# Decoder step: 32-slot expert blocks in four column parts, a w_down read in 8 KB runs, a ring of four experts, and state updates spread over the projections

**Profile.** How to read it: one execution, slowest core, us unless ns; L and a number is a source line. 1 busy time by engine, 2 the same in 40 slices (tenths; PEclk the granted TensorE clock), 3 DMA queues, 4 the chain that set the end, 5 groups by cost and what they waited for, 6 DMA issues and landing times.

```text
span 851.8 us, 12509 instructions
## 1 busy us (share of the span) xinstructions
PE 776.1 (91%) x4888; PEld 603.4 (71%) x4888; DVE 381.9 (45%) x750; ACT 275.8 (32%) x513; POOL 75.5 (9%) x100
## 2 busy tenths in 40 slices
PE   6799999999999989999999978899988888887994
PEld 3789889798689788899999856755544444444872
DVE  3649423655394655594447457412111111113433
ACT  5444533132022132542434352322221112224332
POOL 3000040030020120100000151000000000000211
PEclk9999999999699999999999996999999999999997
DMA  9452425453443453445544157299999999997001
GB/s 282 138 149 75 124 58 146 160 175 105 155 148 100 161 192 105 163 152 150 149 148 148 50 200 294 99 362 416 417 417 418 418 418 416 417 418 294 1 0 62
DMA packets 76112, 176.74 MB, mean 207 GB/s; under 512 B 6227, under 2 KB 51635, under 8 KB 67876
## 3 DMA queue, kind: packets, MB, share of 16 engines
q1 hardware_dynamic: 70612, 155.99, 50.6%
q0 software_dynamic: 5456, 20.15, 6.6%
HBM read 165.15 MB, written 10.97 MB: 207 GB/s over the span
## 4 chain that ended last, share of the span: by engine, by line
PE 67%; DMA 16%; DVE 9%; ACT 4%; issue 1%; SPq 0%; POOL 0%; DVEq 0%; ACTq 0%
DMA egu<-in_w_up_dram 15%; PE bank L558 9%; PE bank L559 9%; PE bank L560 9%; PE bank L859 8%; PE bank L969 4%; PE bank L712 3%; PE bank L870 2%; ACT w_hi L1020 2%; DVE w_lo L1444 2%; PE bank L830 2%; PE bank L651 2%; PE bank L949 1%; PE bank L718 1%; PE bank L627 1%
## 5 line engine op out<-in xcount | busy, mean ns | idle before, releaser
L1444 DVE TENSOR_TENSOR w_lo<-wring,w_hi 128x1024 fp32r<-128x1024 f32 x84 | 102.6, 1225 | 134.6 <-ACT w_hi L1020 134.3
L558 PE MATMUL bank<-h_hi,w_hi 128*128 128x320 f32 x448 | 140.3, 313 | 10.9 <-DVE w_lo L1444 5.8
L1020 ACT ACTIVATE w_hi<-wring 128x1024 fp32r<-128x1024 f32 x84 | 88.5, 1057 | 171.3 <-PE bank L560 163.9
L859 PE MATMUL bank<-egu,xb 128*64 128x256 f32 x1024 | 119.3, 386 | 26.3 <-DMA egu<-in_w_up_dram 23.2
L559 PE MATMUL bank<-h_lo,w_hi 128*128 128x320 f32 x448 | 141.2, 315 | 0.0
L560 PE MATMUL bank<-h_hi,w_lo 128*128 128x320 f32 x448 | 139.7, 312 | 0.0
L859 PEld LDWEIGHTS bank<-egu,xb 128*64 128x64 f32 x1024 | 74.2, 138 | 62.2 <-issue 30.7
L558 PEld LDWEIGHTS bank<-h_hi,w_hi 128*128 128x128 f32 x448 | 86.3, 193 | 15.1 <-issue 7.4
L560 PEld LDWEIGHTS bank<-h_hi,w_lo 128*128 128x128 f32 x448 | 85.9, 192 | 0.0
L559 PEld LDWEIGHTS bank<-h_lo,w_hi 128*128 128x128 f32 x448 | 85.9, 192 | 0.1
L870 PE MATMUL bank<-ed,eh 128*64 128x512 f32 x256 | 62.0, 604 | 0.0
(11 more groups left out here) (393 smaller groups left out, 1261.1 us busy)
## 6 DMA issues: line engine op xcount, KB each, us to landing
wring<-in_w_in_dram SPq DMA_DIRECT2D x32, 1024.0 KB, 5.6
egu<-in_w_gate_dram SPq DMA_DIRECT2D x32, 1024.0 KB, 16.1
egu<-in_w_up_dram SPq DMA_DIRECT2D x32, 1024.0 KB, 18.2
ed<-in_w_down_dram SPq DMA_DIRECT2D x32, 1024.0 KB, 18.7
cbuf<-in_state_mlstm_C_dram POOLq DMA_DIRECT2D x4, 2048.0 KB, 8.3
out_dram<-cbuf POOLq DMA_DIRECT2D x4, 2048.0 KB, 8.5
wring<-in_w_sout_dram SPq DMA_DIRECT2D x4, 1024.0 KB, 5.2
wring<-in_w_a_dram SPq DMA_DIRECT2D x4, 1024.0 KB, 5.2
```

What stands on the lines that cost most here:

```text
L558: pe.matmul(bk[:, 0:T], w[:, k, 0, :], hi[:, k, 0:T], start=(k == 0), stop=False)
L859: last = pe.matmul(b_gu[s][j * CAP:(j + 1) * CAP, 0:FE], xb[:, s, k, :], egu[s][:, :, k, j * P:(j + 1) * P], start=(k == 0), stop=(k == KD ...
L1020: last = act.activation(hi[:, :, c, :], w[:, :, c * P:c * P + P], ACT.Copy)
L1444: last = dve.tensor_tensor(lo[:, :, a], w[:, :, a], hi[:, :, c, :].bitcast(F32), ALU.subtract)
```

**Timings so far.**

- time, median of 3 runs: 852.67 us (851.63 to 852.73)
- profiled execution, its own time: 853.85 us
- its span in the profile: 851.8 us
- TensorE busy: 776.1 us (91%)
- VectorE / ScalarE busy: 381.9 / 275.8 us
- read from HBM: 165.15 MB
- chain that ended last: PE 67%, DMA 16%, DVE 9%, ACT 4%

**Computes.**

```python
h = rms_norm(x, g_mix)
xm, v, o_pre, i_pre, f_pre, s_b, s_c, s_x, gate_a, gate_b = jnp.split(h @ w_in, points, axis=-1)
# mLSTM, per head (4 heads, head dim 256), state C of 256 x 256 per sequence:
num = w_inter[..., None] * einsum('bhtd,bhde->bhte', q, c) + einsum('bhts,bhse->bhte', s, vh)
c_new = decay[..., None, None] * c + einsum('bhsd,bhse->bhde', wk, vh)
n_new = decay[..., None] * n + sum(wk, axis=2)
# short convolution
u, sconv_new = causal_depthwise_conv(s_c * s_x, sconv_buf, w_sconv)
y_b = (s_b * u) @ w_sout
x = x + (sigmoid(gate_a) * y_a + sigmoid(gate_b) * y_b) @ w_o
# experts: w_gate, w_up (32, 1024, 256), w_down (32, 256, 1024)
for e in range(32):
    he = silu(hf @ w_gate[e]) * (hf @ w_up[e])
    out = out + combine[:, e:e + 1] * (he @ w_down[e])
```

**Patch.**

- The block of an expert is 32 slots instead of 64. gate and up run in four column parts of 32 with 128 moving columns each, instead of two of 64 with 256; down in four parts of 256 columns instead of two of 512. The tiles between them shrink to 64 columns, the turns of the result from four transposes to two. Experts with more than 32 tokens now take additional blocks.
- w_down is read with two neighbouring rows per partition (8 KB in one piece), where it was read as two rows 128 apart (4 KB each); the columns of gate and up are taken with stride 2 to match.
- The ring holds four experts. The fourth place lies in memory that the earlier stage uses, and is first loaded once the last tile of `pp` is computed.
- The new states of a head are computed between the tiles of the following projection, in pairs of sequences: two matmuls with 32 rows each, in rows 0 to 31 and 32 to 63 of the array and into two banks, instead of one with 64 rows of which all but 8 are zeroed. They are stored and loaded in two halves.
- The taps of the short convolution are taken tile by tile, the first by ScalarE, instead of in one piece by VectorE. The rows of k for head h + 2 are computed among these tiles too.

```diff
@@ -46,18 +46,21 @@
 PLE = 256
 EPS = 1e-6
 NEG = -1e30
-CAP = 64
+CAP = 32
+FQ = FE // 4
 WIDE = 96
 PAIRS = 2 * T
 SLOTS = PAIRS + CAP
 ST = PAIRS // P
 JX = -(-T // CAP) - 1
 MAXB = PAIRS // (CAP + 1)
-RING = 3
+RING = 4
+SPARE = 3
 FIRST = RING + E % RING
 WR = 3
 QC = D // 4
 ACC = 3
+PAIR = (0, 2, 1, 3)
...
+        for s in range(RING - 1):
             egu[s] = new(f"egu{s}", [P, 2, KD, FE])
             ed[s] = new(f"ed{s}", [P, 2, D])
+        egu[3] = at("egu3", [P, 2, KD, FE], plan["hT"][0])
+        ed[3] = at("ed3", [P, 2, D], plan["egu3"][1])
...
             moved(sp, ("wo", KD - 1))
             sp.wait_ge(stored, 16 * 6)
             sp.wait_ge(tailn_stored, 32)
-            sp.wait_ge(c_stored, 16 * H)
+            for i in range(2):
+                sp.wait_ge(c_stored[i], 16 * H)
             sp.wait_ge(cp_stored, 16 * H)
...
             for e in range(RING):
+                if e == RING - 1:
+                    sp.wait_ge(acc_full, index[("pp", KD - 1)] + 1)
                 load_gu(e, slot(e), gu_landed[slot(e)])
                 load_d(e, slot(e), d_landed[slot(e)])
 
 
...
-            with sp.Fori(0, (E - FIRST) // RING) as i:
+            rounds = (E - RING - 1) // RING
+            with sp.Fori(0, rounds) as i:
                 for j in range(RING):
                     s = slot(j + 1)
-                    sp.wait_ge(gu_full, 3 * i + (j + 2))
-                    load_gu(3 * i + (RING + j + 1), s, gu_landed[s])
-                    sp.wait_ge(y_full, 3 * i + (j + 1))
-                    load_d(3 * i + (RING + j), slot(j), d_landed[slot(j)])
-            sp.wait_ge(gu_full, E - RING)
-            load_gu(E - 1, slot(E - 1), gu_landed[slot(E - 1)])
-            for e in (E - 2, E - 1):
+                    sp.wait_ge(gu_full, RING * i + (j + 2))
+                    load_gu(RING * i + (RING + j + 1), s, gu_landed[s])
+                    sp.wait_ge(y_full, RING * i + (j + 1))
+                    load_d(RING * i + (RING + j), slot(j), d_landed[slot(j)])
+            for e in range(RING * rounds + RING, E):
+                if e + 1 < E:
+                    sp.wait_ge(gu_full, e + 2 - RING)
+                    load_gu(e + 1, slot(e + 1), gu_landed[slot(e + 1)])
                 sp.wait_ge(y_full, e + 1 - RING)
                 load_d(e, slot(e), d_landed[slot(e)])
...
@@ -703,15 +727,22 @@
                     last = pe.matmul(b_num[c][:, TP:TP + WIDE], zs[:, c * P:c * P + P], perm[:, :], start=False, stop=True, skip_group_check=True)
                 last.then_inc(pv_full, 1)
 
-            def states(h):
-
-                pe.wait_ge(wk_ready, h + 1)
-                for b in range(NB):
-                    def mms(bk):
-                        for d in range(2):
-                            last = pe.matmul(bk[:, d * DH:(d + 1) * DH], wkm[:, b, d:DH:2], vn[0:NS, 2, h * DH:(h + 1) * DH], start=True, stop=True)
-                        return last
-                    fill(("C", h, b), mms)
+            def c_pair(h, i):
+
+                if i == 0:
+                    pe.wait_ge(wk_ready, h + 1)
+                    pe.wait_ge(hm_ready, h + 1)
+                else:
+                    pe.wait_ge(c_taken, NB * h + 2 * i)
+                b = PAIR[i]
+                for d in range(2):
+                    for r in range(2):
+                        q = slice(32 * r, 32 * r + 32)
+                        last = pe.matmul(b_num[r][:, d * DH:(d + 1) * DH], wkm[q, b, d:DH:2], vn[q, 2, h * DH:(h + 1) * DH], start=True, stop=True)
+                last.then_inc(c_full, 1)
+
...
+            def state_part(h):
+
+                def part(m):
+                    if m < 4:
+                        c_pair(h, m)
+                    elif m == 4:
+                        prompt_state(h)
+                    elif m == 5 and h + 2 < H:
+                        kn_rows(h + 2)
+                return part if h >= 0 else None
...
@@ -742,17 +785,17 @@
                 fill(("to", j), mms)
             scores(0)
             qk(1)
+            kn_rows(1)
             for h in range(H):
-                linear(MID[h][0], h_hi, h_lo, tiles=range(KD - 1))
+                linear(MID[h][0], h_hi, h_lo, tiles=range(KD - 1), after=state_part(h - 1))
                 pv(h)
                 linear(MID[h][0], h_hi, h_lo, tiles=(KD - 1,))
-                states(h)
+                if h + 2 < H:
+                    qk(h + 2)
                 head_sums(h)
                 if h + 1 < H:
                     scores(h + 1)
-                if h + 2 < H:
-                    qk(h + 2)
-            linear("o", h_hi, h_lo)
+            linear("o", h_hi, h_lo, after=state_part(H - 1))
             for j in range(2):
                 if j == 0:
...
                 for k in range(KD):
-                    for j in range(2):
-                        last = pe.matmul(b_gu[s][j * CAP:(j + 1) * CAP, 0:FE], xb[:, s, k, :], egu[s][:, :, k, j * P:(j + 1) * P],
+                    for j in range(4):
+                        a, q = divmod(j, 2)
+                        last = pe.matmul(b_gu[s][j * CAP:(j + 1) * CAP, 0:2 * FQ], xb[:, s, k, :], egu[s][:, :, k, P * a + q:P * a + P:2],
                                          start=(k == 0), stop=(k == KD - 1))
                 return last
 
             def turn_h(s):
-                return pe.transpose(b_ht[:, 0:P], sg[:, s, :], ident[:, :])
+                for a in (0, FQ):
+                    last = pe.matmul(b_ht[a:a + FQ, 0:FQ], sg[:, s, :], ident[:, a:a + FQ], start=True, stop=True)
+                return last
 
             def down(s):
 
                 for j in range(2):
-                    for c in range(2):
-                        last = pe.matmul(b_y[c * CAP:(c + 1) * CAP, :], eh[:, s, j * CAP:(j + 1) * CAP], ed[s][:, j, c * 512:(c + 1) * 512],
+                    for c in range(4):
+                        last = pe.matmul(b_y[c * CAP:(c + 1) * CAP, 0:QC], eh[:, s, j * CAP:(j + 1) * CAP], ed[s][:, j, c * QC:(c + 1) * QC],
                                          start=(j == 0), stop=(j == 1))
                 return last
 
             def turn_y():
-                for q in range(4):
+                for q in range(2):
                     last = pe.transpose(b_yt[:, q * P:(q + 1) * P], yb[:, q * P:(q + 1) * P], ident[:, :])
                 return last
...
                 with pe.Fori(0, extra) as i:
                     pe.wait_ge(xb_landed, 48 * i + 48)
                     pe.wait_ge(xb_xb, i + 1)
-                    gate_up(1).then_inc(xb_gu, 1)
+                    gate_up(SPARE).then_inc(xb_gu, 1)
...
@@ -1085,9 +1131,25 @@
                     r, c = divmod(n, 2)
                     f = ("qk", h, n)
                     take(f, ((kT if r else qT)[:, p, c, :], wide(f)), scale=1.0 if r else DH ** -0.5)
+
+            def take_kn(h):
                 for i, (t0, n) in enumerate(TILES):
                     f = ("kn", h, i)
-                    take(f, (kn[0:n, p, i, :], acc(f)[0:n, 0:DH]))
+                    take(f, (kn[0:n, h % 2, i, :], acc(f)[0:n, 0:DH]))
+
+            def take_states(h, m):
+
+                if h >= 0 and m == 4:
+                    if h:
+                        act.wait_ge(cp_stored, 16 * h)
+                    take(("Cp", h), (cpn[:, :, :].rearrange("p a b -> p (a b)"), acc(("Cp", h))[:, :]))
+                if h >= 0 and m == 5 and h + 2 < H:
+                    take_kn(h + 2)
+
+            def first_tap(m):
+
+                act.wait_ge(cxe_ready, m + 1)
+                act.activation(uT[:, m, :], cxe[:, m, 0:UE - 2], ACT.Copy, scale=cols[:, m, R_SCW:R_SCW + 1]).then_inc(u_first, 1)
 
             def exps(h):
...
+
+                return a[:, i:NB:2, :]
+
+            def c_rows(a, h):
+                return a[0, :, h].rearrange("b (p d) e -> p b (d e)", p=P)
+
             def load_c(h):
-                pool.dma_start(cbuf_rows, I["state_mlstm_C"][0, :, h].rearrange("b (p d) e -> p b (d e)", p=P)).then_inc(c_landed, 16)
+                for i in range(2):
+                    if h:
+                        pool.wait_ge(c_stored[i], 16 * h)
+                    pool.dma_start(half(cbuf_rows, i), half(c_rows(I["state_mlstm_C"], h), i)).then_inc(c_landed, 16)
 
             load_wqk(0)
             pool.wait_ge(acc_full, index[("x", KD - 1)] + 1)
...
@@ -1349,20 +1427,20 @@
                 moved(pool, ("kn", h, 2))
                 if h:
                     pool.wait_ge(acc_full, index[("n", h - 1)] + 1)
-                pool.tensor_tensor(wkm[:, :, :], kn[0:NS, p, 2:3, :].to_broadcast([NS, NB, DH]),
-                                   wsel[:, h, :].unsqueeze(2).to_broadcast([NS, NB, DH]), ALU.mult)
+                pool.tensor_tensor(wkm[:, :, :], kn[0:NS, p, 2:3, :].to_broadcast([NS, 4, DH]),
+                                   wsel4[:, h, :].unsqueeze(2).to_broadcast([NS, 4, DH]), ALU.mult)
                 for i in range(2):
```

(126 more changed lines are left out.)

102 lines of the change are left out of this document (60 added, 42 removed).

**Forecast.** TensorE was taken to bound the kernel up to 500 us, DMA in the experts. From 852.7 us, 22 for the heads and 17 for the experts were subtracted, giving 813.7, stated as 814; range 802 to 832 in 8 of 10 cases.

**Outcome.** New time over old: 0.9666, so faster.

The changed kernel takes 823.93 us, median of 4 runs (823.21 to 826.08), against 852.7 us (851.63 to 854.04): ratio 0.9666, 95% interval 0.9643 to 0.9689, 28.8 us less. The profiled execution, the slowest of the four, took 826.08 us with a span of 824.3 us, so the two traces lie 27.5 us apart (851.8 to 824.3).

What follows compares the result with a forecast made beforehand.

Steps and rivals of the forecast that it cites:

- A fourth expert fills 7.5 us of idle queue: Start of the experts, 520 to 560 us: a fourth ring place lets one more expert load in idle DMA time, 7.5 us.
- Halving TensorE's work doesn't shorten a DMA-bound stretch, but places are released earlier at its start (8 us) and the tail is 2 us shorter: Experts: gate and up take about 2 us instead of 3.7, freeing places earlier, about 8 us; last expert's tail 2 us shorter.
- 8 KB runs count as nothing: Expert loads of w_down: no gain, since gate and up already come in such runs and the rate doesn't change between them.
- The sum of the expert stage, 17 us: Experts: fourth ring place, earlier release of places and shorter last tail together, taken as 17 us less.
- The heads gain 22 us: Heads: state matmuls 21 us less, spread taps about 3 back, new waits 2 against; about 22 us gained.
- State matmuls, 21 us less: Heads: 35.0 us for 64 products become 14 in 32 pairs at about 430 ns, if the two row parts overlap.
- Taps and waits for VectorE, 3 us less: Heads: taps keep VectorE busy 4.96 us in 5 while TensorE loses 1.6; spreading them gives back about 3 us.
- New waits, 2 us: Heads: allowance of 2 us for waits the change adds, set against the gains of states and taps.
- The low clock in the second head's states goes away: Heads: state matmuls' 35.0 us put partly down to clock 0.50 in their second round; no separate size given.
- The rival, additional blocks: Expert routing: each block past 32 tokens reloads 7.5 us, chain about 6; one gives 828, three about 870; slower 0.04 overall.
- The danger that the clock falls in a half idle TensorE: TensorE, half idle: a falling clock as a lesser danger than extra expert blocks, some 8 us; no chance of its own.

**Why the prediction was right, and where it was wrong.**

The forecast was 814 us, 802 to 832; 823.9 was measured. The sign and the range held. The expert stage came out near its size, in part by luck; the heads brought about half of what was put down.

**Main cause.** 28.8 us went away, 27.5 between the two traces: 18.2 in the expert stage and 10.7 ahead of it, in the heads, with 1.4 lost behind. The expert stage is bound by DMA, and what shortened it most was less idle time of the queue at its start. From the first load to the last down matmul it went from 276.6 to 258.4 us; in four windows of 10 us, from 31 us after the first load on, the queue moved 13.2 MB instead of 7.8, which is 12.8 us at 422 GB/s. In steps, each from a kernel with one more part taken back: blocks of 64 slots instead of 32, 7.2 us more (265.6); then a ring of three instead of four, 7.3 more (272.9); then all that is left of the old expert code, the 4 KB runs above all, 3.7 more (276.6). In times, the kernel with only the ring of three took 7.3 us more than the changed one, and the one with only the blocks of 64 took 9.0 us more. The split between the stages is less sure in the times than in the traces: with the new experts and the heads as before the kernel took 837.87 us, by the ratios 14.4 us less than the kernel before and 14.1 more than the changed one, each with an interval of 4 to 5 us either way.

**"A fourth expert fills 7.5 us of idle queue": right.** With three places the queue moved 38 GB/s in the 10 us where it moved 320 with four, and the kernel took 7.3 us more.

**"Halving TensorE's work doesn't shorten a DMA-bound stretch, but places are released earlier at its start (8 us) and the tail is 2 us shorter": right in kind, a little large.** The blocks of 32 are worth 7.2 us of stage where 10 were put down for both. The gate and up matmuls of one expert take 2.0 us in four parts and 3.7 in two, both at a granted clock of 1.00. Over the whole stage, with the clock at 0.81, they took 2.7, and TensorE's waits for weights rose from 23.2 to 62.3 us: most of the work saved was turned into waiting. Only until the queue is full (about 550 us), and behind the last transfer, did it bring time. The Trainium skill, TensorEngine Tiling (Array Packing), "Theoretical Speedup", gives up to 2x for a dimension of 64 or less and up to 4x for 32 or less. This trace agrees: 3.7 against 2.0 us is a factor of 1.85 of the possible 2 between the two. The Trainium skill, on the same page, "Instruction Overhead", warns not to take the factor from a dimension that is already small; no run here tests that.

**"8 KB runs count as nothing": too small.** The steady rate was 418 GB/s with w_down in 4 KB runs and 422 with 8 KB, all else equal, and the stage was 3.1 us shorter with 8 KB. The sign that the rate did not change between gate, up and down in the windows of before was no evidence, since a window of 10 us and more mixes all three. In the whole time the effect is not separable (824.09 us with 4 KB runs against 823.93). The Trainium skill, DMA: Bandwidth & Descriptors, "Why small descriptors are slow (HBM only)", names a fixed cost of about 3 cycles per packet with 32-byte beats; as an estimate by that page, 3 in 131 cycles for 4 KB against 3 in 259 for 8 KB, on a third of the bytes, is 0.4%, while 1% was measured.

**The sum of the expert stage, 17 us against 18.2 measured: partly luck.** The fourth place and the smaller blocks, for which the 17 were put down, brought 14.5; the 8 KB runs and the layout, put at nothing, made up the rest.

**"The heads gain 22 us": too large; 10.7 by the first expert load of the traces.** Ahead of it TensorE was busy 15.7 us less, where 21 were put down, and idle 5.0 us more, where 1 less was put down (3 given back, 2 for new waits).
- State matmuls, 21 us less: they went from 35.0 to 18.2 us, 16.8 less; all other matmuls together rose by 1.1. The row parts do overlap: four products in pairs take 1.14 us, where four took 1.86 in the old form at the full clock (16 products in 7.45 us, in the first head). But 0.86 was put down for them: a pair was put at about 430 ns, the mean duration of one record of before, and took 570. Of the 16.8 us about 5 are the clock: the old group took 12.6 us in the second head, most of it at 0.50, against 7.45 in the first.
- Taps and waits for VectorE, 3 us less: more, since the waits of the tile matmuls for the low parts in the heads (4.9 us) and of the old state matmuls (2.7 us) are gone.
- New waits, 2 us: this is the term that failed. 11.8 us came. States in one block behind the last tile had stood between ScalarE's squares and the column sums that read them; once they moved between the tiles of the next projection, TensorE waited 6.7 us in four waits for the squares. Two waits of the k rows for a free bank are 3.5 us, a wait of q and k for one 0.8, and a wait for the next head's state, stored and loaded again, 0.8. With the 7.6 us that are gone, this leaves 4.2 of the 5.0 us of added idle time; the rest is a wait for an input at the kernel's start that was 0.8 us longer. With the column sums put behind the next scores, 4.5 of the 6.7 us of waits stayed, as the chain from squares to sums to ScalarE's copy is serial, and the kernel took 823.57 us against 823.93, which the intervals do not tell apart. So that these waits cost the whole kernel their length is arithmetic on the rows, not shown by a time.

**"The low clock in the second head's states goes away": right.** The clock was 0.50 there before, and again with the old heads and the new experts (0.50 from 220 to 225 us); in the changed kernel it is 1.00 in the windows of the heads up to 310 us.

**The rival, additional blocks:** none ran. 32 gate transfers landed and 165.15 MB were read, as before.

**The danger that the clock falls in a half idle TensorE:** it fell to 0.81 among the experts, and the steady queue did not slow: it moved 422 GB/s, as with blocks of 64 slots, where the clock was 1.00. Behind the experts, the 80 matmuls of the combination took 13.5 us instead of 12.0, part of them at the lower level, which is the 1.4 us lost there. That is not shown to come from the half idle experts: the same matmuls took 13.5 us with blocks of 64 slots too, and 12.0 with 4 KB runs, where the clock among the experts was 0.83. Why some profiles have this stretch and others not stays open.

**What to carry to other kernels.**

In a stage bound by a full DMA queue, look for the time in which the queue isn't full: here 40 us near its start held 12.8 of the 18.2 us won, and such time can be priced ahead as bytes missing against the steady rate. Before work is moved off a place, ask which latency it covered there: here 6.7 us of waits appeared exactly where the state matmuls had been. When a cost is probed by doing work twice, see in the trace that the probe did not bring a cost of its own; going back to the larger blocks, with fewer instructions, gave 9 us where issuing every matmul twice said 18.

**What was not expected of the hardware.**

- With the expert matmuls issued twice (8760 matmul instructions instead of 6200) TensorE waited 7.0 us for issue behind a loop in which DMA was full, and the same for 3.9, 1.4 and 0.8 us inside; the instruction queue carried 39 packets instead of 33.
- Going from 4 KB to 8 KB runs on a third of the bytes raised the steady rate from 418 to 422 GB/s.
- A moving operand taken with stride 2 made the gate and up matmuls of an expert slightly slower at a granted clock of 1.00: 2.04 to 2.08 us against 1.95 to 1.96 with contiguous columns in blocks of 32 slots, and 3.84 against 3.67 in blocks of 64.
